# Two more blocks of the even layers turned by DMA transposes instead of TensorE transposes

## The chip, the cores and the metric

The kernel runs on the 8 cores of one Trainium2 chip. The cores exchange nothing: each takes one prompt sequence (2048 rows) and 16 of the 128 sample sequences (16 x 8 = 128 rows). The metric is the device time of the slowest core in microseconds (us), and lower is better. TensorE is called PE below, VectorE DVE, ScalarE ACT, GpSimd POOL and SyncE SP, as in the profile.

## The reference, cut to what matters

```
for l in range(4):                       # layers 0 and 2 even, 1 and 3 odd
    h = rms_norm(x, norm_pre[l])         # rows of 1024
    z = h @ w_in[l]                      # 1024 -> 6 * 512
    even: y = concat(zb * conv3(zc * zh) * silu(ga),
                     scale * W_grp(window_mean(p) - p) * silu(gb))
    odd:  y = concat(u * (tril(W_s) LN(v) + b) * silu(gc),
                     silu(LN(dwconv31(za * sigmoid(zb)))) * silu(gd))
    o = y @ w_out[l]                     # 1024 -> 1024
    x = x + rms_norm(o, norm_post[l])
```

The matrix products contract over the 1024 features. PE needs the contracted index on the partitions, while a normed row of h lies along the free axis of one partition. So every tile of 128 normed rows must be turned before the input projection; this turning is what the change is about.

## The kernel before

Each layer is cut into nine blocks b = 0 to 8: four of 256 prompt rows, then block 4 with the 128 sample rows, then four more of 256 prompt rows. A block of a layer is a step `st`; the 36 steps run one after another, and every engine has its own program that goes through them. The order of the instructions is written out by hand; semaphores tie the engines together.

In an even layer PE runs, per step: four input projections (p, c, h, ga; 32 matmuls at L318 each), then the two output tiles O0 and O1 of the step before (L351), then the last two input projections (b, gb), and the small product "mix" (L392). While it does this, the rows of the next step are prepared:

- ACT squares them with a row sum (L532), POOL takes the power -1/2 (L1098, L1101), and DVE writes the normed bf16 rows to HB (L765, one instruction per 128-row tile).
- HB is turned into H, 8 x 128 x 128, in one of two ways. `h_turn` does it on PE: eight transposes per tile into PSUM (HT, L368), the first tile ahead of b and the second ahead of gb, and `h_evac` on ACT copies HT to H (L520). `h_dma` does it by one DMA transpose per tile, issued from ACT's queue (L562).
- The first input projection of the next step waits for the last of these tiles (semaphore `hev`).

Which way is used is a flag of the step, `dma_turn`. The lines of the DMA way:

```python
            for ti in range(st.nt):
                a.wait_ge(*S.h.at((st.si, ti)))
                a.dma_start_transpose(out=H[:, st.si % 2, :, ti * 128:(ti + 1) * 128], in_=HB[:, ti, :]).then_inc(
                    *S.hev.up((st.si, ti), 16))
```

On ACT `h_dma(st.nx)` stands behind the two squares of the output tiles (`post_square`, L551), at the place where `h_evac` stands.

Other transfers run at the same time. SP's queue stores the finished rows of the step before (y_p<-XT, 512 KB per tile) and loads later ones (XT<-xp or XT<-y_p). POOL's queue loads weights into the ring of 12 chunks (L1089); inside a layer it does so in blocks 1 and 2, two chunks each:

```python
            if st.b in (1, 2):
                load_chunk(st.chunk0 + 6 + 2 * st.b)
                load_chunk(st.chunk0 + 7 + 2 * st.b)
```

and again in block 8. On DVE the order in an even step is: windows and convolution, the two L765 of the next step, then L775 and L778 for each output tile (`post_rows`), which free the PSUM buffer of that tile. gb waits for O0's buffer and mix for O1's.

Of the kernel before, what the change touches and what calls it, by code (L numbers as in the profile page):

```python
# [18 lines left out]
class Signal:  # L19


    def __init__(self, sem, name, known):
        self.sem = sem
        self.name = name
        self.known = known
        self.n = 0
        self.points = {}
# [35 lines left out]
class Step:  # L63


    def __init__(self, si, l, b, kind, row0, n, q0):
        self.si, self.l, self.b, self.kind, self.row0, self.n, self.q0 = si, l, b, kind, row0, n, q0
        self.par, self.i = l % 2, l // 2
        self.nt = n // 128
        self.nseq, self.T = (16, 8) if kind == "s" else (1, n)  # L70
        self.head = kind == "p" and row0 == 0
        self.tail = kind == "p" and row0 + n == 2048
        self.begins, self.ends = b == 0, b == 8
        self.chunk0 = 8 * l
        self.dma_turn = b in (6, 7, 8)
        self.E = 38 if kind == "s" else 31 + n
        self.RL = 608 if kind == "s" else 31 + n
        self.prev = None
        self.nx = None
        self.before = None  # L80
# [1309 lines left out]
```

## Time and profile before

| | |
|---|---|
| median of 3 runs | 1171.99 us (1166.77 to 1173.77) |
| profiled execution, device time | 1168.51 us |
| span of its slowest core (core 4) | 1167.4 us |
| spans of the 8 cores | 1159.1 to 1167.4 us |
| granted clock, mean of a core | 0.982 to 0.986 of 2.4 GHz |
| busy share on core 4: PE, PE weight loads, DVE, ACT, POOL | 93%, 72%, 61%, 39%, 15% |
| share of the chain that ended last: PE, DMA, DVE, ACT | 75%, 10%, 4%, 3% |
| DMA transposes | 24, median 4.2 us from issue to landing |
| stores of finished rows, y_p<-XT | 64, median 3.8 us from issue to landing |

The device time is 1.1 us more than the span of the slowest core. The chain that ended last is the chain of work followed back from the last instruction; with three quarters of it on PE, the time of a stretch is mostly what PE does there plus what PE waits for. All times of the trace are on core 4, counted from the start of its span.

### The profile page before, as it was taken

Reading aid. Unit: us, or ns where it says so; the run is one execution under the profiler, and the core shown is the slowest. Engines: PE = TensorE matmul, PEld = TensorE weight load, DVE = VectorE, ACT = ScalarE, POOL = GpSimd, SP = SyncE. Lnnn points to the kernel's source line nnn. Section 1 sums busy time; section 2 is a strip of 40 time slices with the busy share of each in tenths; the row PEclk is TensorE's granted clock in tenths of the full one; section 3 lists DMA queues with packets and bytes.
Section 4 is the critical chain, followed back from the end, with each engine's and each line's share of the span. In section 5 each row is a group of like instructions: output and inputs, shape, how many; then the busy total and the mean of one; then the engine's idle time right before and its main releaser. Section 6 shows DMA issues by size and latency. Waiting matters only on the chain.

```text
span 1167.4 us, 27736 instructions; the slowest of 8 cores (1159.1 to 1167.4 us)
## 1 busy us (share of the span) xinstructions
PE 1084.5 (93%) x10803; PEld 839.6 (72%) x10840; DVE 707.2 (61%) x1043; ACT 452.8 (39%) x741; POOL 175.7 (15%) x336
## 2 busy tenths in 40 slices
PE   3599989999999996999999999999999999799995
PEld 3477778777677775777777777877767787577782
DVE  3377876776455463565577777677735555455545
ACT  2244333333444452344443434333334445244333
POOL 3012120112112110111211223011211111011101
PEclk9799999999999998999999999999999999899998
DMA  9967833346948945455782783333693443845421
GB/s 174 177 153 145 174 135 93 92 108 114 231 84 184 197 107 162 98 132 118 133 160 91 145 182 132 105 90 109 107 217 81 119 124 93 181 105 122 105 45 72
DMA packets 96641, 151.70 MB, mean 130 GB/s; under 512 B 32608, under 2 KB 66272, under 8 KB 96480
## 3 DMA queue, kind: packets, MB, share of 16 engines
q1 hardware_dynamic: 37312, 108.83, 32.0%
q0 software_dynamic: 33856, 34.80, 21.6%
q10 hardware_dynamic: 25344, 6.29, 3.2%
q8 instruction: 87, 1.43, 0.5%
q14 instruction: 42, 0.34, 0.1%
HBM read 115.57 MB, written 40.50 MB: 134 GB/s over the span
## 4 chain that ended last, share of the span: by engine, by line
PE 75%; DMA 10%; DVE 4%; issue 3%; ACT 3%; SPq 2%; POOL 1%; ACTq 1%; DVEq 0%; POOLq 0%
PE U L318 48%; PE U L351 15%; PE U L409 5%; DMA BIG<-XEB 4%; PE U L328 3%; DMA RING<-w_in 3%; SPq L1244 2%; PE HT L368 1%; DMA BIG<-sgu_ln_b 1%; DMA H<-HB 1%; DMA XT<-xp 1%; ACT HB L532 1%; PE ML L440 1%; PE ML L419 1%; PE U L392 1%
## 5 line engine op out<-in xcount | busy, mean ns | idle before, releaser
L318 PE MATMUL U<-H,RING 128*128 128x256 bf16 (+1 forms) x6336 | 680.0, 268 | 12.7 <-DMA RING<-w_in 5.4
L318 PEld LDWEIGHTS U<-H,RING 128*128 128x128 bf16 x6336 | 590.5, 98 | 84.5 <-issue 17.2
L351 PE MATMUL U<-RING,YB 128*128 128x512 bf16 x1038 | 230.1, 379 | 2.2 <-DVE YB L808 0.9
L351 PEld LDWEIGHTS U<-RING,YB 128*128 128x128 bf16 x1056 | 102.8, 98 | 123.0 <-issue 3.8
L765 DVE SCALAR_TENSOR_TENSOR HB<-XT,SM,GPRE 128x1024 bf16<-128x1024 f32 x68 | 84.5, 1282 | 22.8 <-POOL SM L1101 22.5
L1098 POOL TENSOR_SCALAR SM<-SM 128x2 f32<-128x2 f32 (+1 forms) x36 | 8.7, 241 | 582.2 <-ACT HB L532 582.2
L551 ACT ACTIVATE T<-U 128x1024 bf16<-128x1024 f32 x68 | 69.4, 1021 | 66.6 <-PE U L351 63.3
L778 DVE SCALAR_TENSOR_TENSOR XT<-U,SM,XT 128x1024 f32<-128x1024 f32 x68 | 87.3, 1284 | 13.1 <-DVE U L775 11.4
L775 DVE TENSOR_TENSOR U<-U,GPOST 128x1024 f32<-128x1024 f32 x68 | 83.4, 1227 | 11.6 <-ACT T L551 11.6
L409 PE MATMUL U<-BIG,WP 128*32 128x256 bf16 (+1 forms) x2304 | 68.3, 281 | 19.8 <-DMA BIG<-XEB 18.8
L409 PEld LDWEIGHTS U<-BIG,WP 128*32 128x32 bf16 x2304 | 61.3, 102 | 28.8 <-issue 27.0
L532 ACT ACTIVATE HB<-XT 128x1024 bf16<-128x1024 f32 x68 | 70.9, 1044 | 17.3 <-DMA XT<-xp 10.5
L921 DVE SCALAR_TENSOR_TENSOR T<-BIG,PAR,T 128x256 f32<-128x256 f32 (+1 forms) x144 | 56.5, 465 | 29.0 <-ACT T L642 29.0
L520 ACT ACTIVATE H<-HT 128x1024 bf16<-128x1024 bf16 x44 | 45.1, 1026 | 50.0 <-PE HT L368 50.0
L328 PE MATMUL U<-RING,H 128*128 128x512 bf16 x254 | 57.8, 379 | 2.5 <-DVE T L975 1.7
L642 ACT ACTIVATE T<-BIG,PAR 128x256 f32<-128x256 f32 (+1 forms) x72 | 29.9, 485 | 75.2 <-DVE BIG L907 75.2
L685 ACT ACTIVATE T<-U 128x1024 f32<-128x1024 f32 (+1 forms) x18 | 17.6, 976 | 103.8 <-PE U L318 102.4
L969 DVE SCALAR_TENSOR_TENSOR XEB<-T,U 128x1024 bf16<-128x1024 f32 (+1 forms) x18 | 21.0, 1165 | 59.6 <-ACT T L685 59.6
L368 PE MATMUL HT<-IDB,HB 128*128 128x128 bf16 x352 | 28.7, 228 | 28.2 <-DVE HB L765 26.9
L582 ACT ACTIVATE BIG<-U,PAR 128x256 f32<-128x256 f32 (+1 forms) x72 | 27.4, 463 | 58.7 <-PE U L409 56.3
L711 ACT ACTIVATE DVN<-U,SM 128x512 bf16<-128x512 f32 x32 | 23.1, 773 | 64.7 <-DVE SM L992 59.0
L368 PEld LDWEIGHTS HT<-IDB,HB 128*128 128x128 bf16 x352 | 23.2, 102 | 34.5 <-issue 32.3
(95 smaller groups left out, 883.2 us busy)
## 6 DMA issues: line engine op xcount, KB each, us to landing
y_p<-XT SPq DMA_DIRECT2D x64, 512.0 KB, 3.8
RING<-w_in POOLq DMA_DIRECT2D x24, 1024.0 KB, 20.3
XT<-y_p SPq DMA_DIRECT2D x48, 512.0 KB, 4.8
BIG<-XEB SPq DMA_DIRECT2D x64, 287.0 KB, 5.3
XT<-xp SPq DMA_DIRECT2D x16, 512.0 KB, 5.6
RING<-w_out POOLq DMA_DIRECT2D x8, 1024.0 KB, 36.0
BIG<-XEB SPq DMA_DIRECT2D x8, 608.0 KB, 10.7
GPRE<-norm_pre SPq DMA_DIRECT2D x4, 512.0 KB, 6.6
```

The costliest lines, as they stand in the source:

```text
L318: ins = pe.matmul(u4(st, name)[:, g, :], lhsT=RING[:, slot(st, c), k, g * 128:(g + 1) * 128], rhs=H[:, st.si % 2, k, 0:st.n], start=(k == ...
L328: ins = pe.matmul(un(st, "v")[:, ti * 512:(ti + 1) * 512], lhsT=H[:, st.si % 2, k, ti * 128:(ti + 1) * 128], rhs=RING[:, slot(st, 3), k, : ...
L351: ins = pe.matmul(un(st, name)[:, hf * 512:(hf + 1) * 512], lhsT=y_in(st)[:, k, ti * 128:(ti + 1) * 128], rhs=RING[:, slot(st, 6 + hf), k, ...
L368: ins = pe.transpose(out=HT[:, k, :], in_=HB[:, ti, k * 128:(k + 1) * 128], identity=IDB[:, :])
L409: ins = pe.matmul(u4(st, "conv")[32 * j:32 * j + 32, J, :], lhsT=WP4[:, m_, q, :], rhs=rhs, start=(m_ == 0), stop=(m_ == 7), tile_position ...
L520: return a.activation(out=out, in_=in_, func=AF.Copy)
L532: a.activation(out=HB[:, ti, :], in_=XT[:, q % NX, :], func=AF.Square, scale=1.0 / 32.0, accum_out=MSP[:, ti:ti + 1]).then_inc(*S.msp.up(( ...
L551: a.activation(out=YSQ[:, :], in_=un(st, "out%d" % ti), func=AF.Square, scale=1.0 / 32.0, accum_out=MSO[:, ti:ti + 1]).then_inc(*S.mso.up( ...
L765: v.scalar_tensor_tensor(out=HB[:, ti, :], in0=XT[:, q % NX, :], scalar=RSP[:, ti:ti + 1], in1=GPRE[:, :], op0=ALU.mult, op1=ALU.mult).the ...
L775: v.tensor_tensor(out=o, in0=o, in1=GPOST[:, :], op=ALU.mult).then_inc(*S.og.up((st.si, ti)))
L778: v.scalar_tensor_tensor(out=x, in0=o, scalar=RSO[:, ti:ti + 1], in1=x, op0=ALU.mult, op1=ALU.add).then_inc(*S.xn.up((st.si, ti)))
L921: v.scalar_tensor_tensor(out=Y3[:, g], in0=SX[:, g, :, k:k + T], scalar=CAW[:, i, k, g:g + 1], in1=Y3[:, g], op0=ALU.mult, op1=ALU.add).th ...
```

## The change

The list of blocks that are turned by DMA gains blocks 3 and 5 in layers 0 and 2. Nothing else is edited.

```diff
-        self.dma_turn = b in (6, 7, 8)
+        self.dma_turn = b in ((3, 5, 6, 7, 8) if l % 2 == 0 else (6, 7, 8))
```

Four steps with two tiles each are affected: 64 TensorE transposes and 8 ACT copies go, 8 DMA transposes come. The rows of block 3 are turned during block 2, those of block 5 during block 4. With the flag set, ACT's square of the step behind (`pre_square`, L532) waits for `hev` where it waited for `ht`.

On PE, in block 2 of layer 0 and the start of block 3 (128x256 are the input projections, 128x512 the output tiles of the step before):

```order
 L318 MATMUL U<-H,RING 128x256 x128
 L351 MATMUL U<-RING,YB 128x512 x32
-L368 MATMUL HT<-IDB,HB 128x128 x8
-L318 MATMUL U<-H,RING 128x256 x32
-L368 MATMUL HT<-IDB,HB 128x128 x8
-L318 MATMUL U<-H,RING 128x256 x32
+L318 MATMUL U<-H,RING 128x256 x64
 L392 MATMUL U<-DVN,PW 128x256 x4
 L318 MATMUL U<-H,RING 128x256 x96
```

The two turns ahead of b and gb are gone, and b and gb follow each other.

On PE in block 4 of layer 0, the samples, before the change (128x128 are the input projections of 128 rows):

```order
L318 MATMUL U<-H,RING 128x128 x128
L351 MATMUL U<-RING,YB 128x512 x32
L368 MATMUL HT<-IDB,HB 128x128 x8
L318 MATMUL U<-H,RING 128x128 x32
L368 MATMUL HT<-IDB,HB 128x128 x8
L318 MATMUL U<-H,RING 128x128 x32
L392 MATMUL U<-DVN,PW 128x128 x4
```

and after it:

```order
L318 MATMUL U<-H,RING 128x128 x128
L351 MATMUL U<-RING,YB 128x512 x32
L318 MATMUL U<-H,RING 128x128 x64
L392 MATMUL U<-DVN,PW 128x128 x4
L318 MATMUL U<-H,RING 128x256 x128
```

Here too b (the first 32 of the 64) follows O1 with nothing between, and gb follows b.

On ACT, in block 2 of layer 0 (L551 the squares of the output tiles, L659 the silu of gb):

```order
 L648 ACTIVATE T<-U 128x1024
 L551 ACTIVATE T,SM<-U 128x1024 x2
-L520 ACTIVATE H<-HT 128x8x128 x2
+L562 DMA_TRANSPOSE H<-HB 128x8x128 x2
 L659 ACTIVATE T<-U 128x1024
 L520 ACTIVATE BIG<-U 128x4x256
```

The two copies are replaced by two DMA issues at the same place. DVE, POOL and SP keep their order.

## Rows read from the trace of the kernel before

**Rows 1.** The page, busy us of each engine, share of the span, instructions.

```profile
PE 1084.5 (93%) x10803; PEld 839.6 (72%) x10840; DVE 707.2 (61%) x1043; ACT 452.8 (39%) x741; POOL 175.7 (15%) x336
```

**Rows 2.** PE in order of time, layer 0, block 2 into 3: start, length, idle before.

```profile
112.52 0.61 PE L368 MATMUL HT<-IDB,HB 128*128 128x128 bf16 x8
112.97 3.66 PE L318 MATMUL U<-H,RING 128*128 128x256 bf16 x32
...
120.84 10.64 PE L318 MATMUL U<-H,RING 128*128 128x256 bf16 x96
```

**Rows 3.** PE in order of time, layer 0, block 4 into 5.

```profile
166.80 0.61 PE L368 MATMUL HT<-IDB,HB 128*128 128x128 bf16 x8 [1.27 <-DVE HB L765]
167.25 1.95 PE L318 MATMUL U<-H,RING 128*128 128x128 bf16 x32
...
170.49 1.95 PE L318 MATMUL U<-H,RING 128*128 128x128 bf16 x32 [0.84 <-DVE XT L778]
173.20 0.38 PE L392 MATMUL U<-DVN,PW 128*128 128x128 bf16 x4 [0.76 <-DVE XT L778]
173.68 14.13 PE L318 MATMUL U<-H,RING 128*128 128x256 bf16 x128
```

**Rows 4.** DVE in order of time, layer 0, block 4.

```profile
165.26 2.48 DVE L765 SCALAR_TENSOR_TENSOR HB<-XT,SM,GPRE 128x1024 bf16<-128x1024 f32 x2 [1.15 <-POOL SM L1101]
```

**Rows 5.** ACT, POOL and PE in order of time, block 2 of layers 0 and 2.

```profile
112.95 1.02 ACT L551 ACTIVATE T<-U 128x1024 bf16<-128x1024 f32 x1 [2.34 <-PE U L351]
...
115.40 1.85 POOL L1089 DMA_DIRECT2D RING<-w_in  x2 [0.24 <-issue]
...
670.55 1.02 ACT L551 ACTIVATE T<-U 128x1024 bf16<-128x1024 f32 x1 [2.34 <-PE U L351]
...
672.73 1.85 POOL L1089 DMA_DIRECT2D RING<-w_in  x2
...
678.44 14.14 PE L318 MATMUL U<-H,RING 128*128 128x256 bf16 x128
```

**Rows 6.** DMA transposes: ACT issue, landing of the second, PE; layers 0, 2.

```profile
219.84 1.02 ACT L551 ACTIVATE T<-U 128x1024 bf16<-128x1024 f32 x1 [2.34 <-PE U L351]
219.99 1.25 ACTq L562 DMA_TRANSPOSE H<-HB  x1
221.32 1.98 ACTq L562 DMA_TRANSPOSE H<-HB  x1
...
H<-HB ACTq DMA_TRANSPOSE x1, 4.6
...
804.24 1.25 ACTq L562 DMA_TRANSPOSE H<-HB  x1
...
812.12 14.13 PE L318 MATMUL U<-H,RING 128*128 128x256 bf16 x128 [0.88 <-DMA H<-HB]
```

**Rows 7.** DMA queues: 192-200, 116.8-117.3, 117.5-121.5, 122-126 us; a store's landing.

```profile
q10 hardware_dynamic: 2112, 0.52, 34.2%
...
q0 software_dynamic: 14, 0.01, 54.8%
...
q0 software_dynamic: 490, 0.50, 98.9%
...
q1 hardware_dynamic: 258, 0.97, 65.9%
q0 software_dynamic: 278, 0.28, 43.7%
...
y_p<-XT SPq DMA_DIRECT2D x1, 512.0 KB, 8.7
```

**Rows 8.** PE after waits in odd layers, 128 small matmuls.

```profile
307.04 3.70 PE L409 MATMUL U<-BIG,WP 128*32 128x256 bf16 x128 [1.70 <-DMA BIG<-XEB]
...
865.15 5.35 PE L409 MATMUL U<-BIG,WP 128*32 128x256 bf16 x128 [2.83 <-DMA BIG<-XEB]
```

**Rows 9.** Windows: us, then busy us per engine, granted clock, DMA share, GB/s.

```profile
866.00:869.00 3.00, 3.00 (x64) 2.79 (x59) 2.83 (x3) 0.00 (x0) 0.44 (x1) 0.50 0.76 216
```

## The prediction, made before the changed kernel ran

> **What bounds the kernel now.** I read the busy shares first, then PE in order of time around the four places that change, then the other engines and the DMA queues there. PE is busy for 93% of the span [rows 1], so what PE loses or is spared counts, unless something else sets the end of that stretch. Two stretches matter, and they have different limits.
>
> Block 2, where block 3 is turned, is bound by PE: from 112.52 to 120.84 us PE has no wait [rows 2]. Block 4, where block 5 is turned, is bound by DVE at its end: PE waits 1.27 us for the normed rows (L765), 0.84 us for L778 ahead of gb and 0.76 us for L778 ahead of mix [rows 3]. Layer 2 repeats both patterns.
>
> **What goes from PE.** A turned tile costs PE 0.45 us, from the start of its eight transposes to the next matmul (112.52 to 112.97) [rows 2]; two tiles cost 0.89 us. In block 2 nothing hides this, so block 3 of each layer starts 0.89 us earlier if its rows are there: layer 0 at 119.95 in place of 120.84, layer 2 at 677.55 in place of 678.44 [rows 2, 5].
>
> In block 4 the same 0.89 us buys nothing. PE is free at 165.53 (166.80 less its wait of 1.27) [rows 3]. Without turns it runs b at once, 1.95 us, and stands at gb at 167.48. But gb waits for L778 of O0 and came at 170.49, mix for L778 of O1 and came at 173.20 [rows 3]. DVE reaches these by a chain of its own: L765 starts at 165.26 behind POOL [rows 4], and the products behind it follow back to back. No instruction of that chain waits for a turn. So block 5 still starts at 173.68; the saved time becomes waiting.
>
> What goes from ACT, 8 copies, is replaced by 8 issues of 1.25 to 1.98 us [rows 6]. Behind them on ACT stands the silu of gb, which cannot start before PE has done gb, some 7 us after the issues. I price this at zero; were ACT late, the product with gb's silu on DVE would be late next.
>
> **What comes, block 5.** The second normed tile is ready at 167.74 (165.26 + 2.48) [rows 4]. Its DMA can be issued at once and lands 4.6 us later at the price of rows 6, at 172.3, against a need at 173.68 [rows 3]: hidden with 1.4 us to spare. But PE now stands idle in one piece from 167.48 to 170.49, 3.0 us, where it used to have three short waits. After an idle time of 1.70 us PE kept its full clock (128 matmuls of L409 in 3.70 us); after 2.83 us the same work took 5.35 us [rows 8], with the granted clock at 0.50, 1.2 GHz, from 866 to 869 us [rows 9]; that cost 1.65 us. With 3.0 us I expect that drop. Part of it falls into the wait of 0.76 us ahead of mix, and 0.7 to 1.0 us is left; bounds 0 and 1.65, taken 0.7, since most of gb is covered.
>
> **What comes, block 3.** The first input projection waits for the second tile's landing. In the steps that already use DMA the first issue comes 0.15 us after the second square starts on ACT (219.84, 219.99), and the second tile lands 5.9 us after the first issue (221.32 + 4.6 = 225.9) [rows 6]. In layer 2 it took longer in one step, and PE waited 0.88 us for it: it came at 812.12, 7.9 us after the issue at 804.24 [rows 6]. In block 2 the second square starts at 112.95 and 670.55 [rows 5], so the issues come at 113.10 and 670.70. With the quiet price of 5.9 us the rows are there at 119.0 and 676.6, against needs at 119.95 and 677.55; with the price of 7.9 us PE would wait about 1.05 us in each layer.
>
> But block 2 is not quiet. POOL issues two weight chunks at 115.40 and 672.73 [rows 5], and the trace of before has no DMA transpose beside a weight load. Queue q0 (the weights) moves its first packets around 117.0, 1.6 us after the issue [rows 7]. From 117.5 to 121.5 only q0 moves, 490 packets on 16 engines at 99% busy, though SP has a store waiting: the store issued there lands after 8.7 us [rows 7], where the median in the table is 3.8. Then the two alternate, 258 packets to 278 from 122 to 126 [rows 7]. So a queue that comes while q0 runs waits some 4.6 us first and then gets one packet for one.
>
> A turned tile is 66 packets per engine (2112 for two tiles over 16 engines), each 0.02 us alone; a packet of q0 costs an engine 0.13 us (4 us over 490/16) [rows 7]. The second tile's packets can start when its issue ends, 3.3 us after the first issue (219.99 to 221.32 + 1.98) [rows 6]: at 116.4 in layer 0, 0.6 us ahead of q0, and at 674.0 in layer 2, 0.3 us ahead of q0 (672.73 + 1.6). They come about together. The bounds are: all 66 ahead of q0, no delay; and all behind its first run and then one for one, 4.6 + 66 x 0.13 = 13.2 us. I take values nearer the lower bound, because the transposes are there first. Layer 0, where the head start is 0.6 of the 1.4 us that a tile moves: 19 packets of q0 in between, 2.5 us. Layer 2: half the tile, 33 packets, 4.3 us.
>
> Layer 0: landing 119.0 + 2.5 = 121.5, a wait of 1.55 us, below the 1.70 us that cost no clock. Layer 2: 676.6 + 4.3 = 680.9, a wait of 3.35 us, above 2.83, so 1.65 us of clock on top.
>
> **The sum.** Layer 0: -0.89 + 1.55 + 0.7 = +1.4. Layer 2: -0.89 + 3.35 + 1.65 + 0.7 = +4.8. Together +6.2 us. Nothing further on takes it up: the steps that follow are bound by PE or by chains that start from PE's results. The profiled execution of 1168.51 us would become 1174.7; the median of the runs is 3.5 us above that execution, and I put the sum on the median: 1178 us, which is 0.5% slower and within the 1% that a measurement of this kernel can tell from no change.
>
> **Rivals.** First, *hidden*: the second tile gets through ahead of the weights. Then block 3 waits 0 to 1.05 us and each layer gives -0.89 + 0 to 1.05 and 0 to 0.7 from block 5: together -1.8 to +1.7 us, 1170 to 1174. For it speaks the head start of 0.3 to 0.6 us; against it the 0.88 us that was short even in a quiet step, and the count of one packet for one. The Trainium skill's page "DMA: Bandwidth & Descriptors", section "Queues, rings and completion order", says that an engine alternates between queues by whole packets, each of which may hold many descriptors. By that rule, a tile made of a few large packets would pass between the weights with little delay, and this rival would be the result; no row of before shows how a tile is cut.
>
> Second, on the slower side, *behind the weights*: the second tile's packets stand behind q0's first run and then alternate. It lands 13.2 us late, at 132.2 and 689.8; PE waits 12.3 us and restarts at the lower clock (1.65 us). Per layer -0.89 + 12.3 + 1.65 + 0.7 = +13.7, together +27: 1199. For it speaks the store that waited 8.7 us; against it that this store came after q0 and not before. It decides above 1%, 11.7 us, once the two layers' waits sum to about 9 us, which is some 5.4 us of delay in each.
>
> Third, *gain*: block 5 pays too and block 3 is hidden; four times 0.89 is 3.6 us, 1168. It needs a DVE chain that a turn holds up, and I see none. It does not reach 1% either.
>
> **How the numbers follow.** The forecast (waits of 1 to 5 us, 1174 to 1184) gets 0.42, hidden 0.28, behind the weights or near it (above 1184) 0.27, gain 0.03. The range has to hold 8 in 10: from 1169, the hidden case with the spread of the runs, to 1191, into the middle of the case behind the weights. Faster by over 1%: 0.02. Slower by over 1%: that case and the upper edge of the forecast, 0.29. Within: 0.69.
>
> **What would show it.** The trace after should have PE's b and gb of block 2 without turns, a wait at the first input projection of block 3 ended by DMA H<-HB, 1 to 2 us in layer 0 and 3 to 4 in layer 2, and a longer issue-to-landing time of the second tile there than in blocks 6 to 8. In block 4 PE should wait about 3 us ahead of gb, and block 5 should start no earlier after block 4's start than before. A landing under 6 us in block 2 would prove the delay wrong; a full clock after block 4's wait would take out the 0.7; waits above 7 us would make it clearly slower.

## The result, and the profile after

The changed kernel takes 1180.74 us at the median of 10 runs, the kernel before 1170.24 us on the same chip. The ratio is 1.009, with a 95% interval of 1.0066 to 1.0114: slower by 0.7 to 1.1%, some 10.5 us. In three of the 10 runs one half of the chip ran at a lower clock throughout (1189.13 to 1366.76 us); the ratio leaves them out, and the median without them is 1179.53 us. The profiled execution took 1176.68 us, 8.2 more than the one of before.

The page of the changed kernel: the span, busy us of each engine, then two DMA queues with packets, MB and share.

```profile
span 1175.6 us, 27629 instructions; the slowest of 8 cores (1170.1 to 1175.6 us)
...
PE 1087.6 (93%) x10776; PEld 838.4 (71%) x10776; DVE 707.5 (60%) x1043; ACT 444.9 (38%) x733; POOL 175.8 (15%) x336
...
q10 hardware_dynamic: 33792, 8.39, 4.6%
q8 instruction: 87, 1.43, 0.5%
```

(q10 carries the DMA transposes, q8 is a queue that loads instructions.) PE has 64 transposes less to do and is nevertheless busy 3.1 us longer than in [rows 1]: matmuls that run at the lower clock count as longer work. The slowest core is now core 3. For a comparison with the rows of before, these are PE's rows of core 4, layer 0, blocks 2 to 5, as in [rows 2, 3]:

```profile
114.64 7.15 PE L318 MATMUL U<-H,RING 128*128 128x256 bf16 x64
121.62 0.60 PE L392 MATMUL U<-DVN,PW 128*128 128x256 bf16 x4
123.16 10.64 PE L318 MATMUL U<-H,RING 128*128 128x256 bf16 x96 [0.93 <-DMA H<-HB]
...
167.68 1.95 PE L318 MATMUL U<-H,RING 128*128 128x128 bf16 x32
172.80 2.66 PE L318 MATMUL U<-H,RING 128*128 128x128 bf16 x32 [3.17 <-DVE XT L778]
175.50 0.58 PE L392 MATMUL U<-DVN,PW 128*128 128x128 bf16 x4
```

b and gb run as one piece of 64, and block 3 waits for its rows. In block 4 the waits for L765, L778 and L778 of [rows 3] have become one, 3.17 us. The same core in layer 2:

```profile
680.93 0.60 PE L392 MATMUL U<-DVN,PW 128*128 128x256 bf16 x4
685.64 15.80 PE L318 MATMUL U<-H,RING 128*128 128x256 bf16 x128 [4.11 <-DMA H<-HB]
...
734.88 1.95 PE L318 MATMUL U<-H,RING 128*128 128x128 bf16 x32 [2.82 <-DVE XT L778]
737.59 0.38 PE L392 MATMUL U<-DVN,PW 128*128 128x128 bf16 x4 [0.76 <-DVE XT L778]
```

Here block 3 waits 4.11 us, and its 128 matmuls then take 15.80 us against 14.14 in [rows 5]. Core 3, the slowest, pays as much already in layer 0:

```profile
128.05 12.99 PE L318 MATMUL U<-H,RING 128*128 128x256 bf16 x96 [5.66 <-DMA H<-HB]
```

The granted clock says why the matmuls got longer; windows of core 4 after its wait in layer 2 and after the short one in layer 0 (columns as in [rows 9]):

```profile
685.70:688.50 2.80, 2.80 (x15) 2.02 (x16) 0.00 (x0) 0.00 (x0) 0.00 (x0) 0.52 0.99 246
...
123.50:126.50 3.00, 3.00 (x30) 2.69 (x28) 2.90 (x6) 0.00 (x0) 0.00 (x0) 1.00 1.04 145
```

After 4.11 us the clock stands near its lower level (0.52, 1.2 GHz), after 0.93 us at the upper one (1.00, 2.4 GHz).

Since the cores differ, the account is made over all of them. The table is worked out from PE's rows of each core; each entry is the mean of 8 cores, in us. "Turn to start" runs from the end of O1 in block 2 to the first input projection of block 3.

| | before | after | difference |
|---|---|---|---|
| start to block 2's O1, layer 0 | 114.32 | 113.87 | -0.45 |
| turn to start of block 3, layer 0 | 8.15 | 10.78 | +2.63 |
| block 3, layer 0 | 30.47 | 31.72 | +1.25 |
| blocks 4 and 5, layer 0 | 47.22 | 47.59 | +0.37 |
| blocks 6 to 8, layer 0 | 85.83 | 87.40 | +1.57 |
| layer 1 and block 0 of layer 2 | 333.97 | 334.72 | +0.75 |
| blocks 1 and 2 of layer 2, up to O1 | 50.24 | 50.24 | 0.00 |
| turn to start of block 3, layer 2 | 8.17 | 10.75 | +2.58 |
| block 3, layer 2 | 28.75 | 29.94 | +1.19 |
| blocks 4 and 5, layer 2 | 46.87 | 46.99 | +0.12 |
| blocks 6 to 8, layer 2 | 87.44 | 85.80 | -1.64 |
| layer 3 | 321.83 | 322.86 | +1.03 |
| span | 1163.3 | 1172.7 | +9.4 |

Some 8.1 us arise at the four places that the change touches, nearly all ahead of and in block 3. The wait there is ended by H from HB on 7 of 8 cores in layer 0 (0.93 to 5.66 us) and on 7 of 8 in layer 2 (3.06 to 4.70).

Why the landing is late is seen on core 4 in layer 2, ACT and POOL in order of time:

```profile
674.37 1.02 ACT L551 ACTIVATE T<-U 128x1024 bf16<-128x1024 f32 x1 [2.34 <-PE U L351]
674.52 1.25 ACTq L562 DMA_TRANSPOSE H<-HB  x1
...
675.86 1.98 ACTq L562 DMA_TRANSPOSE H<-HB  x1
...
676.56 1.86 POOL L1089 DMA_DIRECT2D RING<-w_in  x2
```

and in its DMA queues. Four windows (675.5-677, 677-678.5, 678.5-680, 680.5-685.5; queue, packets, MB, share of 16 engines), and last the second tile's issue with its time to landing:

```profile
q10 hardware_dynamic: 1009, 0.25, 89.5%
q1 hardware_dynamic: 6, 0.02, 4.3%
...
q1 hardware_dynamic: 129, 0.50, 97.7%
q10 hardware_dynamic: 87, 0.02, 6.1%
...
q10 hardware_dynamic: 903, 0.23, 103.0%
q0 software_dynamic: 3, 0.00, 2.9%
...
q0 software_dynamic: 568, 0.58, 87.8%
q1 hardware_dynamic: 58, 0.24, 12.8%
q10 hardware_dynamic: 32, 0.00, 0.9%
...
H<-HB ACTq DMA_TRANSPOSE x1, 9.5
```

q10 carries the two tiles, 2112 packets. The first tile goes through; then a store on q1 takes the engines, and q10 stands still for 1.2 us; then the second tile moves, and its data are through when the weights on q0 have hardly begun. By the trace, 1024 packets of each tile have 256 bytes, the data, and the last 32 have 4 bytes; these close the transfer, and they are why the last row of q10 shows 0.00 MB. The second tile's last data packet begins at 680.25 us. Its 32 closing packets begin between 681.95 and 685.10, in a window with 568 packets of q0. The tile lands 9.5 us after its issue, and PE starts 0.3 us later.

The packets of the other cores say the same. At all 14 waits the data were through 0.3 to 2.4 us before PE stood at block 3. The last closing packet began 1.8 to 5.6 us after the last data packet, and PE started 0.5 to 1.5 us after it. Between the two lie 359 to 599 packets of q0 at 13 of the 14 waits; at the shortest, 0.93 us, there are 114 of q1 instead. At the two places without a wait the last closing packet began 0.02 us after the last data packet. So, by the order in time, PE waited not for the rows of block 3 but for the packets that close their transfer. What holds these back behind other transfers is not shown.

### The profile page after: what moved, and what is told of

It reads as the page before. It is cut to its first block, busy times and chain, and to the rows that moved or that the text cites. A ratio compares the mean times of both kernels' runs of the same rounds, so it can differ in the third digit from the quotient of the medians.

```text
span 1175.6 us, 27629 instructions; the slowest of 8 cores (1170.1 to 1175.6 us)
## 1 busy us (share of the span) xinstructions
PE 1087.6 (93%) x10776; PEld 838.4 (71%) x10776; DVE 707.5 (60%) x1043; ACT 444.9 (38%) x733; POOL 175.8 (15%) x336
## 3 DMA queue, kind: packets, MB, share of 16 engines
q8 instruction: 87, 1.43, 0.5%
## 4 chain that ended last, share of the span: by engine, by line
PE 78%; DMA 10%; DVE 3%; issue 3%; ACT 2%; SPq 1%; POOL 1%; ACTq 0%; DVEq 0%; POOLq 0%
PE U L318 49%; PE U L351 16%; PE U L409 6%; PE U L328 4%; DMA BIG<-XEB 3%; DMA RING<-w_in 3%; DMA H<-HB 2%; SPq L1244 1%; PE HT L368 1%; DMA XT<-xp 1%; PE ML L440 1%; ACT HB L532 1%; PE ML L419 1%; PE U L453 1%; PE U L392 1%
## 5 line engine op out<-in xcount | busy, mean ns | idle before, releaser
L351 PE MATMUL U<-RING,YB 128*128 128x512 bf16 x1056 | 235.5, 381 | 1.1 <-DVE YB L808 0.7
L765 DVE SCALAR_TENSOR_TENSOR HB<-XT,SM,GPRE 128x1024 bf16<-128x1024 f32 x68 | 84.5, 1282 | 22.0 <-POOL SM L1101 14.5
L778 DVE SCALAR_TENSOR_TENSOR XT<-U,SM,XT 128x1024 f32<-128x1024 f32 x68 | 87.3, 1284 | 13.1 <-DVE U L775 11.4
L551 ACT ACTIVATE T<-U 128x1024 bf16<-128x1024 f32 x68 | 69.4, 1021 | 66.4 <-PE U L351 63.2
L409 PEld LDWEIGHTS U<-BIG,WP 128*32 128x32 bf16 x2304 | 59.9, 101 | 24.9 <-issue 23.2
L532 ACT ACTIVATE HB<-XT 128x1024 bf16<-128x1024 f32 x68 | 70.9, 1044 | 11.4 <-DMA XT<-xp 8.3
L328 PE MATMUL U<-RING,H 128*128 128x512 bf16 x272 | 61.6, 379 | 1.3 <-DVE T L975 1.3
L685 ACT ACTIVATE T<-U 128x1024 f32<-128x1024 f32 (+1 forms) x18 | 17.6, 976 | 105.2 <-PE U L318 102.4
L520 ACT ACTIVATE H<-HT 128x1024 bf16<-128x1024 bf16 x36 | 37.0, 1026 | 43.2 <-PE HT L368 43.2
L368 PE MATMUL HT<-IDB,HB 128*128 128x128 bf16 x288 | 23.9, 231 | 28.7 <-DVE HB L765 27.5
L659 ACT ACTIVATE T<-U 128x1024 f32<-128x1024 f32 (+1 forms) x18 | 17.6, 976 | 84.2 <-PE U L318 84.2
L328 PEld LDWEIGHTS U<-RING,H 128*128 128x128 bf16 x272 | 26.4, 98 | 29.8 <-issue 1.5
```

The lines of the kernel that those rows point to most:

```text
L328: ins = pe.matmul(un(st, "v")[:, ti * 512:(ti + 1) * 512], lhsT=H[:, st.si % 2, k, ti * 128:(ti + 1) * 128], rhs=RING[:, slot(st, 3), k, : ...
L351: ins = pe.matmul(un(st, name)[:, hf * 512:(hf + 1) * 512], lhsT=y_in(st)[:, k, ti * 128:(ti + 1) * 128], rhs=RING[:, slot(st, 6 + hf), k, ...
L368: ins = pe.transpose(out=HT[:, k, :], in_=HB[:, ti, k * 128:(k + 1) * 128], identity=IDB[:, :])
L409: ins = pe.matmul(u4(st, "conv")[32 * j:32 * j + 32, J, :], lhsT=WP4[:, m_, q, :], rhs=rhs, start=(m_ == 0), stop=(m_ == 7), tile_position ...
L520: return a.activation(out=out, in_=in_, func=AF.Copy)
L532: a.activation(out=HB[:, ti, :], in_=XT[:, q % NX, :], func=AF.Square, scale=1.0 / 32.0, accum_out=MSP[:, ti:ti + 1]).then_inc(*S.msp.up(( ...
```

## The experiments

The theory from there on: the second tile's closing packets meet POOL's weight chunks; they are late only because the tile is issued behind the second square, and only because weights run. The rivals: the issue on ACT is too late whatever the other queues carry; or the loss has its seat at block 5 or outside the four places. All means below are over 8 cores, worked out as in the table; ratios are against runs of the kernel before on the same chip.

**Block 3 alone by DMA.**

```diff
-        self.dma_turn = b in ((3, 5, 6, 7, 8) if l % 2 == 0 else (6, 7, 8))
+        self.dma_turn = b in ((3, 6, 7, 8) if l % 2 == 0 else (6, 7, 8))
```

> Of the change, only block 3 of the even layers is turned by DMA; block 5 stays on TensorE. Theory (the second DMA transpose of block 3 lands late because POOL's two weight chunks move beside it): the stretch from the end of O1 in block 2 to the start of block 3, 8.15 us before and 10.8 after on the mean of the cores, stays near 10.8 in both layers, block 3 itself stays 1.2 us longer by the clock, and block 4 is as before (0.84 us ahead of gb). Time 7 to 8 us over before, some 1178. Rival (the long wait ahead of gb in block 4 and the clock after it carry the loss): 1170 to 1172.

Measured: 1187.77 us where 1178 was expected, ratio 1.0154 (1.013 to 1.0177): slower than with both blocks. The turn to block 3 grew by 0.76 us in layer 0 and 3.60 in layer 2, block 3 itself by 0.41 and 1.43, blocks 4 and 5 by nothing. So block 3 carries the waits. In layer 0 they were less than expected: 0.46 to 0.60 us on four cores, 3.70 and 3.74 on two; why is not shown. And layer 1 with block 0 of layer 2 grew by 5.65 us, where nothing was edited. PE in order of time, two places: core 0 in the last block of layer 1, core 2 at block 3 of layer 2.

```profile
588.20 6.59 PE L318 MATMUL U<-H,RING 128*128 128x256 bf16 x32 [3.20 <-issue]
...
700.42 14.76 PE L318 MATMUL U<-H,RING 128*128 128x256 bf16 x114 [12.82 <-DMA H<-HB]
```

The first is a wait that the kernel before has on no core: "issue", for nothing that the profile shows. The second (the view ends inside block 3) is a single case among 8 cores in one execution, of the size that the rival "behind the weights" gave (12.3 us). There the data themselves stood among the weights: 647 packets of q0 beside the first tile's, 620 beside the second's.

**Block 5 alone by DMA.** The tuple becomes (5, 6, 7, 8).

> Of the change, only block 5 of the even layers is turned by DMA; block 3 stays on TensorE. Theory: nothing is gained in block 4, TensorE waits some 3 us ahead of gb, the clock falls on some cores, and blocks 4 and 5 together are 0.1 to 0.5 us longer per layer; time within 1 us of before, 1170 to 1171. Rival (block 4 carries the loss): 1176 to 1180. Other rival (DVE or ACT come earlier without the copies): 1 to 2 us faster.

Measured: 1177.86 us where 1170 to 1171 was expected, ratio 1.0072 (1.0049 to 1.0095). Blocks 4 and 5 cost 0.21 us in layer 0 and 0.32 in layer 2, so block 5's turn is nearly free where it stands. Layer 1 and block 0 of layer 2 again grew, by 6.4 us. Core 0, PE and, in the window 587.0 to 587.5, the queue that loads instructions:

```profile
585.76 0.62 PE L368 MATMUL HT<-IDB,HB 128*128 128x128 bf16 x8
589.66 5.33 PE L318 MATMUL U<-H,RING 128*128 128x256 bf16 x32 [3.28 <-issue]
...
q8 instruction: 1, 0.02, 11.8%
```

A load of instructions moves inside this wait, while POOL's four chunks of layer 1's last block are under way (issued at 575.23 to 578.8). The load before it began at 563.3 us, 24 us earlier; in the kernel before the loads of this queue on core 0 lie 11 to 13 us apart there (554.8, 568.1, 580.8, 591.9). The wait also dropped the clock, 5.33 us for work of 3.66.

**Both blocks by DMA, the weights of block 2 loaded in block 3.**

```diff
-            if st.b in (1, 2):
-                load_chunk(st.chunk0 + 6 + 2 * st.b)
-                load_chunk(st.chunk0 + 7 + 2 * st.b)
+            late = 3 if st.par == 0 else 2
+            if st.b in (1, late):
+                c = 8 if st.b == 1 else 10
+                load_chunk(st.chunk0 + c)
+                load_chunk(st.chunk0 + c + 1)
```

> The changed kernel, but in the even layers POOL issues the second pair of weight chunks in block 3 in place of block 2. Theory: without weights beside it the second transpose of block 3 lands 6 to 8 us after the first issue, as in blocks 6 to 8, TensorE waits at most 1.1 us, the stretch from O1 to block 3 is 7.3 to 8.3 us, the clock stays up in block 3. Time 8 us below the changed kernel, 1169 to 1172. Rival (transposes issued at that place are late by themselves, by the stores of finished rows): waits of 3 to 5 us stay, 1180.

Measured: 1177.62 us where 1169 to 1172 was expected, ratio 1.0073 (1.0048 to 1.0098). The wait at block 3 is gone: 7.34 and 7.26 us from O1 to block 3, which is what b, gb and mix need, with ACT's order untouched. But the trouble moved by two blocks: the wait is now at block 5, ended by the same DMA, 0.6 to 5.0 us on 7 cores of 8 in each layer. PE, core 4 at block 3 of layer 2, and core 1 at block 5; then that core's queues from 736.9 to 738.3 us:

```profile
681.40 0.60 PE L392 MATMUL U<-DVN,PW 128*128 128x256 bf16 x4
681.84 14.14 PE L318 MATMUL U<-H,RING 128*128 128x256 bf16 x128
...
735.94 0.39 PE L392 MATMUL U<-DVN,PW 128*128 128x128 bf16 x4
739.92 15.46 PE L318 MATMUL U<-H,RING 128*128 128x256 bf16 x128 [3.59 <-DMA H<-HB]
...
q1 hardware_dynamic: 154, 0.57, 99.8%
...
q10 hardware_dynamic: 32, 0.00, 1.4%
```

At block 3 the weights are the cause, and the rival of the late issue alone falls. The store on q1 is not enough: it still parts the two tiles there on 14 of 16 places, but the closing packets follow the data within 0.02 us on every core. At block 5 it is not the weights alone. They ran beside the first tile's data (52 to 222 packets of q0), but no packet of q0 came behind the second tile's data. Its 32 closing packets were again late, by 1.1 to 2.8 us at 12 of the 14 waits, this time beside 122 to 265 packets of q1, the stores.

**Both blocks by DMA, the weights in blocks 0 and 1.** POOL loads the two pairs of chunks in blocks 0 and 1 of the even layers in place of 1 and 2, ahead of the DMA turns of blocks 3 and 5.

> The changed kernel, with POOL's weight chunks of the even layers loaded in blocks 0 and 1 in place of 1 and 2, so that no weights run beside any DMA turn of blocks 2 to 5. If the second tile of block 3 is late because it shares the DMA rings with the weight chunks: no wait of block 3 for H from HB above 1.1 us, the stretch from the end of block 2 to block 3 falls from 10.8 to 7.3 to 8.3 us in both layers, blocks 4 and 5 stay as in the changed kernel, and the time is near 1171 (8 to 10 us under the changed kernel), give or take 2 us of code loads in layer 1. If the tile is late because of how ACT issues it (behind both squares) whatever the rings carry: the waits stay at 3 to 5 us and the time at 1178 or more.

Measured: 1176.39 us where some 1171 was expected, ratio 1.0046 (1.002 to 1.0072). The stretches are as the theory says: 7.60 and 7.26 us to block 3 (one wait of 0.99 us, on core 5), blocks 4 and 5 at 47.58 and 46.98. At block 3 the closing packets follow the data within 0.02 us on all 8 cores. The time came down by less than expected, and a part was lost elsewhere: from the start to block 2's O1 layer 0 took 118.35 us in place of 113.87. The trace is of the fastest execution, 1169.37 us, so what the others lost is not seen. PE on core 4, block 1, where block 2 is turned, and then the start of block 3:

```profile
90.05 0.61 PE L368 MATMUL HT<-IDB,HB 128*128 128x128 bf16 x8 [2.68 <-DVE HB L765]
...
126.41 0.60 PE L392 MATMUL U<-DVN,PW 128*128 128x256 bf16 x4
126.85 10.64 PE L318 MATMUL U<-H,RING 128*128 128x256 bf16 x96
```

There PE waits 2.68 us for normed rows that it did not wait for before (1.1 to 6.3 us over the cores); that the weights delay the loads at the start is argued from the order of the transfers, not shown apart.

**Both blocks by DMA, issued one square earlier.**

```diff
             post_square(st.prev, 0)
+            if st.kind == "p":
+                h_dma(st.nx)
             post_square(st.prev, 1)
-            h_dma(st.nx)
+            if st.kind == "s":
+                h_dma(st.nx)
```

> The changed kernel, but in the prompt blocks of the even layers ACT issues the DMA transposes between the squares of the two output tiles, some 2 to 3 us sooner; the weight chunks stay in block 2. Theory (who comes first is served first): the second transpose of block 3 has moved before the first weight packet, no wait for it, stretch from O1 to block 3 7.3 us in both layers; the short waits at blocks 7 and 8 (0.4 to 1 us) go too. Time 1166 to 1169, 2 to 4 us below before. Rival (the weights slow every transpose that is in flight beside them, whoever came first): waits of 2 us and more stay, 1175 and above. Risk: the second square starts some 0.3 us later behind the issues; that should cost nothing.

Measured: 1168.75 us, ratio 1.0003 (0.9981 to 1.0026): the whole loss is gone, with the weights where they were. The 2 to 4 us below the kernel before that were expected did not show in the ratio. No core has a wait for H from HB at any block, and at block 3 the closing packets follow the data within 0.02 us on every core. Core 4, layer 2, in order of time on three engines, then the landing of the second tile:

```profile
669.82 2.73 ACTq L562 DMA_TRANSPOSE H<-HB  x2
...
675.00 1.86 POOL L1092 DMA_DIRECT2D RING<-w_in  x2
...
678.77 0.60 PE L392 MATMUL U<-DVN,PW 128*128 128x256 bf16 x4
679.21 14.14 PE L318 MATMUL U<-H,RING 128*128 128x256 bf16 x128
...
H<-HB ACTq DMA_TRANSPOSE x1, 3.6
```

Both tiles are issued 5.2 us ahead of POOL's chunks where it was 2.0, and the second lands 3.6 us after its issue in place of 9.5. With the runs of moved weights this settles it for block 3: either remedy alone removes the wait.

**The early issue in the kernel before.** The same edit, with the tuple as before (6, 7, 8).

> The kernel before (blocks 6 to 8 by DMA), with ACT issuing the transposes of the even layers' prompt blocks between the two squares. Theory (served in order of arrival): the second transposes of blocks 7 and 8 land about 4.5 us after the first issue, the two short waits of layer 2 go, the stretch of blocks 6 to 8 of layer 2 goes from 87.4 to 85.8 us, and nothing else moves: 1.5 us below before, 1167 to 1169. Rival (the early issue delays the second square and with it DVE): 1171 and above.

Measured: 1168.85 us, ratio 0.9996 (0.9977 to 1.0015). So what the early issue brought above is not a gain of its own; the 1.5 us expected here can't be told from none. It does take 1.64 us out of blocks 6 to 8 of layer 2 (85.80 for 87.44), the short waits of [rows 6]; layer 3 came out 1.9 us longer in this execution.

**Blocks 2 and 3, and block 3 alone, both early.** Tuples (2, 3, 6, 7, 8) and (3, 6, 7, 8) with the edit above.

> Early issue, and in the even layers blocks 2, 3, 6, 7 and 8 by DMA, block 5 on TensorE. Blocks 1 and 2, in which blocks 2 and 3 are turned, both load weights. Theory: no waits for the transposes, each of the four turned blocks gives its 0.89 us, the two short waits go (1.5 us): 3.6 + 1.5 = 5 us below before, 1165, less what TensorE's code loads cost at the end of layer 1, since its program is shorter by 64 transposes (0.4 to 1.2 us in the changed kernel, 2 to 3 and more with 32 fewer): 1164 to 1168. Rival (beside weight loads every transpose costs more than it spares, early or not): 1172 and above.

> Early issue, block 3 by DMA and block 5 on TensorE, 32 transposes fewer than before. Theory: stretch from O1 to block 3 7.26 us in both layers, no waits for transposes, blocks 4 and 5 as before (22.4 and 24.85 us): 1.8 + 1.5 us spared. Against it the program of TensorE is as long as in the two runs that left out 32 transposes, so I expect their waits for nothing the profile shows at the last block of layer 1 (2 to 3 us) and in layer 3 (1 to 2 us), with the clock falling behind the first: 1168 to 1173. Rival (those waits belonged to late transposes): none of them, 1166.

Measured: 1168.02 us, ratio 0.9974 (0.9959 to 0.9988), and 1172.61 us, ratio 1.0033 (1.0012 to 1.0053). The first is faster than both kernels: in each layer two blocks that PE bounds. PE on core 4, block 2 into 3 (the view ends inside block 3):

```profile
112.66 7.15 PE L318 MATMUL U<-H,RING 128*128 128x256 bf16 x64
119.65 0.60 PE L392 MATMUL U<-DVN,PW 128*128 128x256 bf16 x4
120.08 5.18 PE L318 MATMUL U<-H,RING 128*128 128x256 bf16 x46
```

O1 to block 3 took 7.51 and 7.35 us, a gain of 0.64 and 0.82; layer 2's way to block 2's O1 shortened by the full 0.89 (50.24 to 49.35). The second turns a block less and is slower by more than that block is worth: its layer 1 with block 0 of layer 2 grew by 4.6 us, again with waits on "issue" (2.1 to 3.3 us at that place on every core, and 1.1 to 2.9 in layer 3).

**Block 5 by DMA with TensorE's turns kept.** The tuple (5, 6, 7, 8); PE still makes its 32 transposes of block 5 into PSUM, where nothing reads them, and ACT's square of the step behind waits for them too. The DMA turn and all results are as in "block 5 alone".

> Block 5 alone by DMA, as in the run with block 5 only, but TensorE keeps its turns of block 5 in block 4 as well; nobody reads their result. Theory of code loads: TensorE's program is as long as before, so the waits of 2 to 3 us at the last block of layer 1 are gone; theory of the clock: the wait ahead of gb is split again, no fall of the clock, blocks 4 and 5 of layer 0 22.37 and 24.85 us on all cores. Time as before, 1169 to 1171. Rival (the DMA transposes themselves, in block 4, cost the time of the run with block 5 only): 1176 to 1178.

Measured: 1172.41 us, ratio 1.0008 (0.9989 to 1.0027), against 1.0072 without the kept turns. Layer 1 with block 0 of layer 2 took 334.17 us in place of 340.38, and no core has a wait on "issue" in the last block of layer 1. PE, core 0, the place of the wait of 3.28 us above:

```profile
581.41 0.62 PE L369 MATMUL HT<-IDB,HB 128*128 128x128 bf16 x8
581.87 3.66 PE L318 MATMUL U<-H,RING 128*128 128x256 bf16 x32
```

By the two ratios, doing more work on PE made the kernel faster by 0.6%. So those waits hang on the number of PE's instructions ahead of that place, not on block 5. The kept turns also split PE's wait in block 4, but block 3 alone, early, has the waits on "issue" with block 4 as before (22.37 and 22.02 us).

The loads on q8 fit this on every core. From 548 to 600 us they lie at most 15 us apart in the kernel before, in its early variant and in this run. In every run with fewer transposes ahead a gap of 20.6 to 24.9 us opens there. In the three runs with 16 fewer in layer 0 the load that ends the gap begins between 0.5 us before and 1.7 us after PE's wait does, on all 24 cores. So PE waits where a load comes late; that q8 is the one that feeds PE, and that weights hold it back, is argued, as the loads themselves were not moved in any run.

**A third block in layer 2, early.** The tuple is (2, 3, 6, 7, 8) in layer 0 and (1, 2, 3, 6, 7, 8) in layer 2.

> The early issue, with DMA turns in blocks 2, 3, 6, 7 and 8 of layer 0 and 1, 2, 3, 6, 7 and 8 of layer 2. If each block that is turned by DMA spares TensorE what the rows of block 2 give (0.45 us a tile, 0.9 a block) and nothing else moves: about 1167, 0.9 under the kernel that turns blocks 2 and 3 early, with the stretch of blocks 0 to 2 of layer 2 shorter by 0.9. If the code loads of TensorE come to lie beside weights again (its program is 16 transposes shorter in layer 2): waits of 1 to 3 us in layer 3, and 1169 to 1173.

Measured: 1167.24 us, ratio 0.9979 (0.9961 to 0.9998), not to be told from two blocks. Block 0, in which block 1 is turned, gave 0.15 us (9.52 to 9.37 from O1 to block 1) in place of 0.89. PE on core 4 there:

```profile
614.03 3.66 PE L318 MATMUL U<-H,RING 128*128 128x256 bf16 x32
619.08 3.65 PE L318 MATMUL U<-H,RING 128*128 128x256 bf16 x32 [1.39 <-DVE XT L781]
...
623.59 14.13 PE L318 MATMUL U<-H,RING 128*128 128x256 bf16 x128 [0.32 <-DVE T L933]
```

As in block 4, DVE ends that stretch, and the spared time becomes waiting.

## Why the prediction was right and where it was wrong

The direction and the chain (a late landing, a wait at block 3, a lower clock behind it) held; three terms of the sum and the argument for the delay did not. The forecast of 1178 us stood on 1171.99 for the kernel before, the median of 3 runs; over 10 runs that is 1170.24. So 10.5 us were lost at the median and 8.2 between the profiled executions, where 6.2 were forecast.

- **0.89 us spared in block 2: right.** b and gb in one piece, 7.26 us from O1 to block 3 where the rows are there (the early issue), against 8.15.
- **Layer 2, wait of 3.35 us and 1.65 of clock: right in size, by luck.** Measured from the table, 10.75 - 7.26 = 3.5 us of waiting and 1.19 of clock. But the argument behind it missed. It had half of the tile mixed one for one with the weights; in fact the tile's data passed ahead of all but a few of them, as the rival "hidden" has it, a store that the sum had left out parted the tiles by some 1.2 us, and only the 32 closing packets met the weights, far slower than one for one (32 beside 568). Nor do the terms follow from the step's own count: with heads of 0.6 and 0.3 of 1.4 us, 38 and 52 of the 66 packets were left to meet q0, 4.9 and 6.8 us; the 19 and 33 that the sum took were a choice nearer the lower bound. The Trainium skill's page "DMA: Bandwidth & Descriptors", section "Queues, rings and completion order", has an engine alternate between queues by whole packets; counted in the packets of the profile, these rows don't agree with an even alternation of q10 and q0 (32 beside 568).
- **Layer 0, wait of 1.55 us and no clock: the term that failed most.** Measured 10.78 - 7.26 = 3.5 us and 1.25 of clock. The step "a head start of 0.6 us in layer 0" put it between quiet and layer 2; but a head start for the data helps little when the closing packets behind them are late, and the waits run from none on one core to 5.66 us on another. This term alone is 3.2 us short.
- **Block 4's turn worth nothing: right.** The waits there merged into 3.17 and 2.82 us, ended by L778 (3.0 was forecast), and block 5 starts 0.1 us later after block 4's start (22.49 for 22.37, 22.12 for 22.02).
- **Block 5, 0.7 us of clock in each layer: too much.** Blocks 4 and 5 cost 0.37 and 0.12. The clock fell after 3.17 us on 7 cores of 8 and after 2.82 on 4 of 8, and then cost gb 0.7 to 1.5 us, most of which lies under the wait ahead of mix, which is gone in those rows. Block 5's rows were there in time, as forecast; the run with the weights in block 3 shows that this hangs on what else moves.
- **"Nothing further on takes it up": wrong in small parts.** Layer 1 gave 0.75 us of new waits on "issue" (0.39 to 1.16 us, on all cores). Short waits for turned rows moved from layer 2 (-1.64) to layer 0 (+1.57), which cancels; why they moved is open, and the early issue removes them in both. Layer 3 came out 1.03 us longer; this stretch lies between 320.2 and 324.0 in the executions of this study, at 323.75 in the kernel before with the early issue, so this can't be told from no effect.

Summed: at the four places +8.1 us, where +6.2 was forecast; layer 0's 3.2 us too few less 0.3 us too many in block 3 of layer 2 and 0.9 too many at block 5. The errors cancel in part, so the total is closer than its terms. Of the rivals, "hidden" held for the data here, and for the landing once the issue came earlier or the weights were away; how a tile is cut, which that rival missed in the rows of before, could be read from [rows 7] (0.52 MB in 2112 packets, some 250 bytes each). "Behind the weights" was seen on one core in one run.

## What to carry to other kernels

A DMA turn that replaces work on the bounding engine is worth that work only where its closing packets get through ahead of the next bulk transfer; that the data are there is not enough. So look up what each queue starts between its issue and its need, and issue it at the first moment its data are ready rather than where the old copy stood. And compare the stretches that were not edited too: with block 5 alone by DMA, 16 transposes a layer less in PE's program went with 6.4 us more there and 0.5 us in the edited ones.

## What the runs showed that was not expected

- PE's waits on "issue" in the last block of layer 1 go with the length of its program ahead: none on any core with the turns kept, 1.9 to 4.0 us with 16 transposes less in layer 0, 0 to 2.1 with 32 less.
- The last 32 of the 2112 packets of two DMA transposes, 4 bytes each, began up to 4.9 us after the data beside the weight queue (core 4, layer 2), while 903 ahead of them moved in 1.5 us. With the weights away or the issue earlier they began 0.02 us after the data.
- The same wait ahead of gb in layer 2, 2.82 us, left the clock at the upper level on cores 1, 3, 4 and 5 (gb in 1.95 us) and lowered it on cores 0, 2, 6 and 7 (3.19 to 3.48 us): the length of the wait alone does not say which.
